# Token norms to all partitions: through a scratch row in DRAM in place of products of ones with diagonals

## What was changed

TensorE's eight products of ones with diagonals, the eight diagonals of VectorE and the two copies of ScalarE are gone. SyncE writes the 1024 values of `rstd` to a scratch row in DRAM, token by token, and reads the row back into `rb` in all 128 partitions. The write is issued between the second and the third piece of `gg`, after a wait for `rstd_ready`; the read is issued behind piece 12 of the weights. VectorE waits for the read before the first key tile. On TensorE the last quarter of the third value product (`vs2`, k = 6 and 7) now stands between the transposes of the ranks and the gate products. The warm-up products use the bank of `kg0`, and GpSimd clears the blocks of `ones` after `kg0`.

```diff
--- before.py
+++ after.py
@@ -126,7 +126,7 @@
 
 
 GROUPS = [(f"kg{_t}", (7, 6, 0, 1, 2, 3, 4, 5)[_t]) for _t in range(TT)]
-GROUPS += [("vs0", 7), ("vs1", 6), ("vs2", 0), ("lrT0", 4), ("lrT1", 5), ("rb0", 2), ("rb1", 3),
+GROUPS += [("vs0", 7), ("vs1", 6), ("vs2", 0), ("lrT0", 4), ("lrT1", 5),
            ("gate00", 1), ("gate01", 4), ("gate10", 5), ("gate11", 7), ("vs3", 6), ("gg", 2), ("vs4", 0), ("vs5", 7),
            ("kT0", 0), ("kT1", 1), ("kT2", 3), ("kT3", 4), ("qs", 5), ("vs6", 6), ("qg", 2), ("vs7", 7),
            ("qsT", 5), ("qgT", 2), ("vg", 0), ("y0", 4), ("y1", 5), ("y2", 7), ("y3", 6)]
@@ -245,7 +245,6 @@
         kgraw = at("kgraw", V, [P, KT, KG])
         kglo = at("kglo", V, [P, KT, KG], F32R)
         kghi = at("kghi", V + 8.5, [P, KT, KG], F32R)
-        diag = at("diag", V + 17.5, [P, TT, P])
         xres = at("xres", V, [P, D])
         q_sb = at("q_sb", V + 4, [P, D])
         qT = at("qT", V + 8, [P, KT, P])
@@ -295,6 +294,8 @@
         kcomb = small[:, 134:136]
         rstd_sq = small[:, 136:144]
 
+        rstd_row = nc.dram_tensor("rstd_row", (TT, P), F32, kind="Internal").ap()
+
         ps_all = ctx.enter_context(nc.psum_tensor("ps_all", [P, 8, HALF], F32))
 
         def bank(name):
@@ -315,7 +316,8 @@
         xn_squared, xn_used = sem("xn_squared"), sem("xn_used")
         ones_ready = sem("ones_ready")
         consts_ready, kgw_hi, kgw_lo, x_hi, x_lo = (sem(n) for n in ("consts_ready", "kgw_hi", "kgw_lo", "x_hi", "x_lo"))
-        rstd_ready, diag_ready, log_ready, sums_ready = (sem(n) for n in ("rstd_ready", "diag_ready", "log_ready", "sums_ready"))
+        row_written, rb_landed = sem("row_written"), sem("rb_landed")
+        rstd_ready, rstd8_ready, log_ready, sums_ready = (sem(n) for n in ("rstd_ready", "rstd8_ready", "log_ready", "sums_ready"))
         lr3_ready, wgu_hi, wgu_lo, decay_ready, own_keys = (sem(n) for n in ("lr3_ready", "wgu_hi", "wgu_lo", "decay_ready", "own_keys"))
         kt_made = sem("kt_made")
         kt_hi, xt_hi, xt_lo, y_hi, y_lo = (sem(n) for n in ("kt_hi", "xt_hi", "xt_lo", "y_hi", "y_lo"))
@@ -429,7 +431,13 @@
             pieces(FIRST["vs"], FIRST["vs"] + 4)
             for t in range(TT):
                 tile(t, io["x_n"][t])
-            pieces(FIRST["gg"], 13)
+            pieces(FIRST["gg"], FIRST["gg"] + 2)
+            sp.wait_ge(rstd_ready, 1)
+            with nc.allow_non_contiguous_dma(reason="one value of a token each"):
+                sp.dma_start(rstd_row.rearrange("t p -> p t"), rstd[:, 0:TT]).then_inc(row_written, 16)
+            pieces(FIRST["gg"] + 2, 13)
+            sp.wait_ge(row_written, 16)
+            sp.dma_start(rb[:], rstd_row.rearrange("t p -> (t p)").unsqueeze(0).to_broadcast([P, SEQ])).then_inc(rb_landed, 16)
             for t in range(2):
                 tile(TT + t, io["mem_n"][t])
             pieces(13, FIRST["ks"])
@@ -472,7 +480,8 @@
             st.mark(pool.tensor_copy(ident_b[:], ident[:]))
             pool.tensor_copy(negm_b[:], negm[:]).then_inc(consts_ready, 1)
 
-            wait_full(pool, "rb1")
+            wait_full(pool, "kg0")
+            pool.wait_ge(consts_ready, 1)
             pool.memset(ones[0:SBD, SBD:P], 0.0)
             pool.memset(ones[SBD:P, 0:SBD], 0.0).then_inc(blocks_ready, 1)
 
@@ -523,7 +532,7 @@
 
             pe.wait_ge(ones_ready, 1)
             for _ in range(WARM_UP):
-                pe.matmul(bank("rb0")[:, 0:P], ones[:], ones[:], start=True, stop=True)
+                pe.matmul(bank("kg0")[:, 0:P], ones[:], ones[:], start=True, stop=True)
 
 
             def key_product(k, t, tokens, keys, first=False, last=False):
@@ -565,9 +574,9 @@
                 token_group(name, group, bank(group)[:, 0:width], lambda k: xhi[:, k, 0:P], lambda k: xlo[:, k, 0:P], per, ks_=ks_,
                             last_use=last_use)
 
-            def value_products(t):
+            def value_products(t, ks_=range(KT)):
                 tk = slice(t * P, (t + 1) * P)
-                token_group("vs", f"vs{t}", bank(f"vs{t}"), lambda k: xhi[:, k, tk], lambda k: xlo[:, k, tk], last_use=t == TT - 1)
+                token_group("vs", f"vs{t}", bank(f"vs{t}"), lambda k: xhi[:, k, tk], lambda k: xlo[:, k, tk], last_use=t == TT - 1, ks_=ks_)
 
             def ranks_turned():
 
@@ -578,14 +587,6 @@
                     for t in range(4):
                         ins = pe.transpose(bank(f"lrT{hf}")[0:3 * RANK, t * P:(t + 1) * P], lr3[:, 4 * hf + t, :].bitcast(F32), ident[:])
                     ins.then_inc(full(f"lrT{hf}"), 1)
-
-            def rstd_rows():
-                pe.wait_ge(diag_ready, 1)
-                for hf in range(2):
-                    wait_bank(pe, f"rb{hf}")
-                    for t in range(4):
-                        ins = pe.matmul(bank(f"rb{hf}")[:, t * P:(t + 1) * P], ones[:], diag[:, 4 * hf + t, :], start=True, stop=True)
-                    ins.then_inc(full(f"rb{hf}"), 1)
 
             def gates():
                 pe.wait_ge(wgu_hi, 1)
@@ -605,9 +606,9 @@
 
             value_products(0)
             value_products(1)
-            value_products(2)
+            value_products(2, range(0, 6))
             ranks_turned()
-            rstd_rows()
+            value_products(2, range(6, KT))
             gates()
             value_products(3)
             own("gg", "gg")
@@ -975,9 +976,6 @@
             for hf in range(2):
                 wait_full(act, f"lrT{hf}")
                 act.activation(lrt[:, hf * HALF:(hf + 1) * HALF], bank(f"lrT{hf}")[0:3 * RANK, :], ACT.Copy).then_inc(freed(f"lrT{hf}"), 1)
-            for hf in range(2):
-                wait_full(act, f"rb{hf}")
-                act.activation(rb[:, hf * HALF:(hf + 1) * HALF], bank(f"rb{hf}"), ACT.Copy).then_inc(freed(f"rb{hf}"), 1)
             for f in range(2):
                 for hf in range(2):
                     g = f"gate{f}{hf}"
@@ -1011,7 +1009,7 @@
             act.preload_act_table_set("natural_log_exp_and_others")
             high("qg")
             wait_full(act, "qs")
-            act.wait_ge(diag_ready, 1)
+            act.wait_ge(rstd8_ready, 1)
             act.activation(qtok[:, 0:512], bank("qs"), ACT.Identity, scale=rstd8).then_inc(freed("qs"), 1)
             value_tile(6)
             wait_full(act, "qg")
@@ -1316,9 +1314,7 @@
             st.settle(high_part)
             dve.tensor_tensor(lr3[:, :, RANK:2 * RANK], lrs[:], lr3[:, :, 0:RANK].bitcast(F32), ALU.subtract).then_inc(lr3_ready, 1)
             dve.wait_ge(consts_ready, 1)
-            for t in range(TT):
-                dve.tensor_scalar(diag[:, t, :], ident[:], rstd[:, t:t + 1], None, ALU.mult)
-            dve.tensor_scalar(rstd8, rstd[:, 0:1], GDK ** -0.5, None, ALU.mult).then_inc(diag_ready, 1)
+            dve.tensor_scalar(rstd8, rstd[:, 0:1], GDK ** -0.5, None, ALU.mult).then_inc(rstd8_ready, 1)
             st.mark(dve.tensor_tensor(rstd_sq, rstd[:, 0:TT], rstd[:, 0:TT], ALU.mult))
             dve.tensor_scalar(kgt[:, 0, :], kgt[:, 0, :], rstd[:, 0:1], None, ALU.mult).then_inc(own_keys, 1)
             low("gg")
@@ -1374,8 +1370,7 @@
             for t in range(2, TT - 1):
                 earlier_low(t)
 
-            for hf in range(2):
-                wait_evacuated(dve, f"rb{hf}")
+            dve.wait_ge(rb_landed, 16)
 
             def key_tile(g):
                 f, c = g // 2, slice((g % 2) * HALF, (g % 2 + 1) * HALF)
```

## The program it belongs to

```python
def rms_norm(x, w):
    xf = x.astype(jnp.float32)
    y = xf * lax.rsqrt(jnp.mean(xf * xf, axis=-1, keepdims=True) + RMS_EPS)
    return (y * w.astype(jnp.float32)).astype(x.dtype)

def parallel_mixer(h, w_in, w_gk_up, b_gk, gla_norm_w, sb_norm_w, w_out):
    proj = h @ w_in
    q_g, k_g, v_g, g_g, gk_lr, q_s, k_s, v_s = jnp.split(proj, split_points(), axis=-1)
    gk = (jax.nn.log_sigmoid((gk_lr @ w_gk_up + b_gk).astype(jnp.float32)) / GLA_GATE_NORMALIZER)
    o_g = gla_chunked(q_g, k_g, v_g, gk)
    o_g = rms_norm(o_g, gla_norm_w) * jax.nn.silu(g_g...)
    o_s = stick_breaking_attention(heads(q_s), heads(k_s), heads(v_s))
    o_s = rms_norm(o_s, sb_norm_w)
    return jnp.concatenate([o_g, o_s], axis=-1) @ w_out

def reference(x, mem, ...):
    x = x + parallel_mixer(rms_norm(x, mix_norm_w), ...)
    x = x + memory_cross_attention(rms_norm(x, xattn_norm_w), rms_norm(mem, mem_norm_w), ...)
    x = x + swiglu(rms_norm(x, ffn_norm_w), ...)
    return x
```

## Where the time went without the edit

| what | value |
|---|---|
| time, median of 3 runs | 396.39 us (395.55 to 397.3) |
| profiled execution, its own time | 395.19 us |
| span of the profiled core (core 1) | 393.5 us |
| spans of the 8 cores | 388.8 to 393.5 us |
| PE busy | 384.8 us, 98% |
| DVE busy | 267.4 us, 68% |
| ACT busy | 256.2 us, 65% |
| DMA, mean over the span | 213 GB/s |

### Its profile

The page is one execution under the profiler, slowest core; times in us unless marked ns, Lnnn a source line. Parts: engine busy times, 40 slices in busy tenths (PEclk is TensorE's granted clock), DMA queues, the critical chain, the costliest instruction groups (busy, mean ns, idle before and its releaser), DMA issues.

```text
span 393.5 us, 5730 instructions; the slowest of 8 cores (388.8 to 393.5 us)
## 1 busy us (share of the span) xinstructions
PE 384.8 (98%) x2096; PEld 320.1 (81%) x2096; DVE 267.4 (68%) x339; ACT 256.2 (65%) x404; POOL 2.4 (1%) x15
## 2 busy tenths in 40 slices
PE   7999999999999999999999999999999999999995
PEld 7998888888989797786777777888888888888884
DVE  1576228853922355637999964985579999999862
ACT  3567797677722205045787999797687997767750
POOL 2000000000000000000000000000000000000000
PEclk9899999999999999999999999999999999999998
DMA  7997926476732232059933315999999999999801
GB/s 192 306 324 246 290 101 180 142 215 167 233 125 81 90 81 81 2 194 265 327 124 117 100 53 171 305 337 336 343 322 320 348 339 343 302 338 348 285 0 55
DMA packets 24283, 83.88 MB, mean 213 GB/s; under 512 B 2832, under 2 KB 4160, under 8 KB 24128
## 3 DMA queue, kind: packets, MB, share of 16 engines
q1 hardware_dynamic: 24256, 83.51, 65.6%
HBM read 82.97 MB, written 0.52 MB: 212 GB/s over the span
## 4 chain that ended last, share of the span: by engine, by line
PE 95%; DMA 2%; ACT 1%; issue 1%; SPq 0%; DVE 0%; DVEq 0%
PE ps_all L484 26%; PE ps_all L486 25%; PE ps_all L485 25%; PE ps_all L531 6%; PE ps_all L519 4%; PE ps_all L739 2%; PE ps_all L766 2%; DMA xraw<-x_t 2%; PE ps_all L868 1%; PE ps_all L689 1%; PE ps_all L587 0%; ACT xhi L952 0%; PE ps_all L598 0%; PE ps_all L776 0%; ACT whi L935 0%
## 5 line engine op out<-in xcount | busy, mean ns | idle before, releaser
L1285 DVE TENSOR_TENSOR wlo<-raw,whi 128x1024 fp32r<-128x1024 f32 x128 | 149.8, 1221 | 32.2 <-ACT whi L935 32.0
L935 ACT ACTIVATE whi<-raw 128x1024 fp32r<-128x1024 f32 x124 | 122.4, 1055 | 3.9 <-DMA raw<-weights 3.8
L484 PE MATMUL ps_all<-whi,hTb_hi 128*128 128x512 f32 x104 | 41.0, 394 | 0.0
L486 PE MATMUL ps_all<-wlo,hTb_hi 128*128 128x512 f32 x104 | 40.6, 391 | 0.0
L485 PE MATMUL ps_all<-whi,hTb_lo 128*128 128x512 f32 x104 | 40.5, 389 | 0.0
L484 PE MATMUL ps_all<-whi,xhi 128*128 128x512 f32 (+1 forms) x96 | 36.8, 384 | 0.0
L486 PE MATMUL ps_all<-wlo,xhi 128*128 128x512 f32 (+1 forms) x96 | 36.6, 381 | 0.0
L485 PE MATMUL ps_all<-whi,xlo 128*128 128x512 f32 (+1 forms) x96 | 36.5, 380 | 0.0
L484 PE MATMUL ps_all<-whi,mhi 128*128 128x512 f32 x64 | 27.2, 425 | 0.0
L484 PE MATMUL ps_all<-xhi,whi 128*128 128x512 f32 x64 | 25.5, 399 | 0.0
L486 PE MATMUL ps_all<-wlo,mhi 128*128 128x512 f32 x64 | 25.1, 392 | 0.0
(11 more groups left out here) (222 smaller groups left out, 748.2 us busy)
## 6 DMA issues: line engine op xcount, KB each, us to landing
raw<-weights SPq DMA_DIRECT2D x128, 512.0 KB, 11.7
xn<-x_n SPq DMA_DIRECT2D x15, 512.0 KB, 4.7
xraw<-x_t SPq DMA_DIRECT2D x7, 512.0 KB, 11.4
kgraw<-w_kg SPq DMA_DIRECT2D x8, 136.0 KB, 10.6
xn<-mem_n SPq DMA_DIRECT2D x2, 512.0 KB, 7.7
mraw<-mem_t SPq DMA_DIRECT2D x1, 1024.0 KB, 6.1
xraw<-x_t SPq DMA_DIRECT2D x2, 256.0 KB, 3.0
xres<-x_n SPq DMA_DIRECT2D x1, 512.0 KB, 5.2
```

What stands on the lines that cost most here:

```text
L484: pe.matmul(dst, s_hi, m_hi, start=first, stop=False, skip_group_check=True)
L486: return pe.matmul(dst, s_hi, m_lo, start=False, stop=last, skip_group_check=True)
L935: act.activation(w_hi_of(p)[:], raw[RAW_SLOT[p][0]][:], ACT.Identity).then_inc(hi_made["act"], 1)
L1285: dve.tensor_tensor(w_lo_of(p)[:], raw[RAW_SLOT[p][0]][:], w_hi_of(p)[:].bitcast(F32), ALU.subtract).then_inc(lo_made["dve"], 1)
```

## Expected

TensorE was taken to bound the kernel, with 95% of the chain that ended last. Removing 1.88 us of its queue less about 0.5 us of waiting gave 396.4 - 1.3 = 395.1 us, range 393.4 to 398.0.

## Timing with the edit

Change in run time: +3.4%.

The changed kernel takes 411.31 us (median of 6 runs, 406.97 to 412.63) against 396.27 us before (395.33 to 397.89, beside it). The ratio is 1.0344, with a 95% interval of 1.0304 to 1.0384: 3.4% slower, 14 to 15 us.

A forecast was written before the change was run, and what follows sets the result against it.

The forecast's parts named there:

- some 11 us would be enough for the write and the pieces behind it: After rstd near 46.6 us, the write and the gg pieces behind it would have some 11 us, expected to be enough.
- the risk: Transfers: write holds the queue over 10 us, third gg piece late, TensorE stands about 5 us, 400 us; slower had 0.20.
- The sum of 1.3 us of gain: On TensorE, 1.88 us of diagonal products less a 0.5 us wait: a gain of 1.3 to 1.4 us.
- the diagonal products hold TensorE's queue for 1.88 us: Diagonal products start at 50.60 us, gate products behind them at 52.48, so 1.88 us of TensorE's queue go.
- the wait for the copies of the ranks: Before the gate products, TensorE would wait 0.4 to 0.6 us for ScalarE to copy the ranks out.
- TensorE runs without a gap at this place: Where the change acts TensorE has no gap, so what leaves its queue there should leave the end.
- the read of the row is off the path: The scratch row's read would land long before the keys; no size given.

## Looking back

### Why the prediction was wrong

The main cause: the changed kernel writes 1024 four-byte values side by side into DRAM, each as a packet of its own. That write of 4 KB took 15.2 to 20.4 us to land, by core, and held up the weight pieces that shared the DMA engines with it, so that TensorE stood and its clock fell. The write alone, added to the kernel before, took it from 396.29 to 409.74 us (ratio 1.0338, 1.0293 to 1.0382); the whole change gives 1.0344 (1.0304 to 1.0384). The same change with the row written as 128 runs of 32 bytes (it then comes back with the tokens in another order) took 395.72 us.

Point by point:

- **The failed step: that some 11 us would be enough for the write and the pieces behind it.** The prediction gave the write no price; no row of before has 4-byte writes. By its own rows the room was 59.38 less 46.6, 12.8 us, so the 11 left something for the pieces' issue, and it was far too little. On the profiled core of the changed kernel the norms were ready at 48.92 us, the third piece of `gg` was issued at 49.38, behind the write, and landed 21.56 us later, 22.0 us after the norms; it was split on VectorE from 72.06, and TensorE had waited 3.10 us for it. The prediction did name this as the risk, with 400 us for "over 10 us", and gave slower a chance of only 0.20.
- **The price of the risk was too small.** It counted only the pieces behind the write. The second piece of `gg` was issued before the write and was still in flight. On the profiled core ScalarE waited 4.82 us for it, and because the program has ScalarE split it first, the copies of the ranks stood behind that wait, and TensorE another 3.82 us for the copies. Which piece costs most differs by core: on cores 1, 2 and 3 TensorE stood 7.2 to 8.8 us for those copies, on cores 5, 6 and 7 7.3 to 11.6 us for the third piece.
- **The clock added to it, and the prediction has no term for it.** On the profiled core the granted clock was 1.00 from 47.9 to 54 us before the change, and 0.73 after it, then 0.78, 0.78 and 0.79 in the stretches to 60, 70 and 78 us: part of each lay at the lower level, 1.2 in place of 2.4 GHz, after TensorE had stood. 23 matmuls took 0.63 us or so in place of 0.39 and followed each other at 0.43 in place of 0.23 us, about 4.6 us in all, and the gate products took 2.04 in place of 1.19.
- **The sum on this core:** 9.1 us of waits less 0.75 before, 4.6 for slow matmuls, 0.9 for the gate products, less 2.0 for the diagonal products that left: about 11.9 us. The transposes of the decays start 11.7 us later than on the same core before (88.93 against 77.27), the first key tile 12.9 us later, and the span is 13.0 us longer (405.4 against 392.4); what adds the 1.3 us behind the transposes is open. Of the waits, 2.20 us before the transposes are not the write's: they are for the norms, and the first six of the slow matmuls follow that wait.
- **The sum of 1.3 us of gain was mis-sized as well.** That the diagonal products hold TensorE's queue for 1.88 us on the core that was read, and that the wait for the copies of the ranks takes some 0.4 us of it back, was right: with the write as 32-byte runs five cores waited 0.35 to 0.44 us there, one 0.23 and two not at all. That TensorE runs without a gap at this place was true of that core but not of all: before the change it stood 0.75 and 1.06 us on two others for late norms. The transposes were also moved 1.36 us earlier, and in the kernel with 32-byte runs the norms came at 46 to 51 us, depending on when a core's token tiles had landed. On five of eight cores the transposes then waited 1.0 to 2.6 us for them. On a core where the norms came at nearly the same time before and after (49.47 and 49.73 us), the gate products started only 0.54 us earlier. That kernel had a ratio of 0.9984 (0.9957 to 1.0011), so a gain of 0.6 us is likelier than one of 1.3, and neither none nor 1.3 is excluded. The wait is read from rows and wasn't taken away by itself.
- **Right:** holding the pieces back until the norms are there costs nothing (396.15 us with the hold alone, ratio 0.9992, 0.9967 to 1.0016), and the read of the row is off the path: it was issued at 78.57 us, landed 6.7 us later, and the first key tile ran at 153.6.
- **Moving the write doesn't mend it.** Issued 18 us later, behind piece 12 of the weights, it took 22.68 us on the slowest core, SyncE waited for it before the read and the next weights, and the kernel took 407.03 us.

Why the write is slow is settled in part. It isn't the count: 512 values side by side still took 14.5 to 19.0 us, while 1024 values 64 bytes apart landed in 3.6 to 5.7 us, with the kernel at 395.29 and 395.9 us. It is that single values written by separate packets lie close together in DRAM: 16 bytes apart the landing was 4.3 to 8.0 us, 4 bytes apart at least 7.6. How large the region is in which they hinder each other is open. It doesn't follow the number in 64 bytes alone, since 128 values side by side landed in 7.6 to 13.8 us, and 1024 in 16.3 to 21.3; and 32-byte runs, two in each 64 bytes, landed fastest, with an eighth of the packets. Counted in a larger region the landings are in order too, but for the last two, whose ranges overlap: in 1 KB of DRAM lie 256 values (medians 19.4 and 17.3 us), 128 (8.8), 64 (5.9), 16 (4.2) and 2 (4.6). No run kept the spacing and changed only the size of the region.

The Trainium skill, on the page DMA: Bandwidth & Descriptors (Specifications), says that below 512 bytes the DMA engine does a read-modify-write. Packets that must read and rewrite the same few bytes would have to wait for one another, which fits the runs, but no run here shows the memory's side. The runs also show that being below 512 bytes isn't enough to be slow: 32-byte runs landed in 2.2 to 3.9 us.

### What to carry to other kernels

Before a small transfer goes into a queue of large ones, ask how its packets lie at the target: a turned write that puts single values of many partitions side by side in DRAM can nearly stop all transfers of the core for 15 us or more, also those issued before it. Write as the data lies in SBUF (a run per partition) or leave 64 bytes for each value, and do the turning elsewhere; reading a spaced row back wasn't run here, and its price is open. When an engine's work is moved earlier into room that was won, look on all cores at when its input is ready; the slowest core decides.

### What the runs showed of the hardware

- A DMA of 4 KB whose issue takes 0.39 us can hold up a core's DMA engines for 15 to 20 us. While it does, the profile shows them busy to nine tenths at 13 GB/s (51 to 61 us of the changed kernel), so the busy share alone looks like heavy traffic; the rate tells it apart.
- A transfer issued some 7 us earlier in the same queue is delayed as well: the second piece of `gg` was issued by 41.65 us, the write at 48.95, and ScalarE waited for the piece until 55.99; with the pieces held back in the same way and no write, ScalarE waited 1.2 us at most for weight pieces there.
- The landing time of single-value writes goes by how densely they lie (1024 values: 19.4 us at 4 bytes apart, 5.9 at 16, 4.2 at 64, 4.6 at 512), and much less by how many they are (17.3 us for 512 values).
